# Four experts in a fixed first group, and rows gathered one step ahead, in a mixture-of-experts decoder step

## What was changed

Experts 0 to 3 form the first group, whatever their counts, with room for 96 rows each; the other 28 are sorted into the seven groups that follow, the largest of them left to the late blocks. The first group's gate matrices are loaded at the start of mixing instead of after the sorting. The gathers of the first three passes are issued at the end of `mix_and_route`, as soon as `token` is written. The loop's first gather is issued ahead of the last group's scatters, and each turn of the loop gathers the rows of the next, so one block more of slots is kept.

```diff
...
 PASSES = (3, 3, 3, 3, 3, 3, 2, 2)
+FIXED = STRIPS
 EXPERTS_IN = (4, 4, 4, 4, 4, 4, 4, 3)
...
 LATE_BLOCKS = 32
-SLOT_BLOCKS = STRIP_BLOCKS + LATE_BLOCKS
+SLOT_BLOCKS = STRIP_BLOCKS + LATE_BLOCKS + 1
 WEIGHT_COLS = KC * D_EXPERT
...
         self.order = sb("order", [1, EXPERTS], I32)
+        self.gathered = [nc.alloc_semaphore(f"ex_gathered{p}") for p in range(3)]
         self.weights_in = [[nc.alloc_semaphore(f"ex_weights_in{b}{h}") for h in range(2)] for b in range(2)]
 
+    def gather(self, gp, t, n, p):
+
+        gp.indirect_dma_start(out=t["mix"].w_out[:, p, :], out_offset=None, in_=t["h_ffn"],
+                              in_offset=bass.IndirectOffsetOnAxis(ap=self.token[:, n:n + 1], axis=0)).then_inc(self.gathered[p], 16)
+
     def experts_of(self, sp, g):
 
-        return [sp.value_load(self.order[0:1, 1 + STRIPS * g + j:2 + STRIPS * g + j], min_val=0, max_val=EXPERTS - 1) for j in range(EXPERTS_IN[g])]
+        if g == 0:
+            return range(FIXED)
+        first = 1 + STRIPS * (g - 1)
+        return [sp.value_load(self.order[0:1, first + j:first + j + 1], min_val=0, max_val=EXPERTS - 1) for j in range(EXPERTS_IN[g])]
 
...
             to = self.matrix[m % 2][:, j, :].rearrange("p (k n) -> p k n", k=rows)
-            sp.dma_start(to[:, at, :], t[name][bass.ds(e, 1), :, :].rearrange("e (p k) n -> p (e k) n", k=rows)[:, at, :]).then_inc(self.weights_in[m % 2][half], 16)
+            of_expert = t[name][e:e + 1, :, :] if isinstance(e, int) else t[name][bass.ds(e, 1), :, :]
+            sp.dma_start(to[:, at, :], of_expert.rearrange("e (p k) n -> p (e k) n", k=rows)[:, at, :]).then_inc(self.weights_in[m % 2][half], 16)
 
...
                 sp.dma_start(x[:, :], t["x_all"][0:P, :]).then_inc(x_in, 16)
+                for half in range(2):
+                    t["expert"].load_half(sp, t, 0, half, t["expert"].experts_of(sp, 0))
+
                 def finish(i):
...
 
-                sp.wait_ge(order_kept, 1)
-                first_group = t["expert"].experts_of(sp, 0)
-                for half in range(2):
-                    t["expert"].load_half(sp, t, 0, half, first_group)
                 sp.wait_ge(x_stored, 16 * TILES)
...
                 plan(v_.scalar_tensor_tensor(key_col[:, :], count_col, float(EXPERTS), expert_col, ALU.mult, ALU.subtract))
+                v_.tensor_scalar(key_row[:, 0:FIXED], iota[:, 0:FIXED], -1.0, -1e5, ALU.mult, ALU.add)
+                plan(v_.tensor_scalar(key_col[:, :], key_col[:, :], sorted_col, fixed_key, ALU.mult, ALU.add))
                 plan(v_.tensor_scalar(above[:, :], key_row[:, :], key_col[:, 0:1], None, ALU.is_gt))
...
                 plan(v_.tensor_reduce(in_group[:, :], group_steps[:, :], AX.X, ALU.add))
-                v_.tensor_scalar(few[:, :], in_group[:, :], 6.0, None, ALU.is_ge)
-                v_.tensor_scalar(fewest[:, :], in_group[:, :], 7.0, None, ALU.is_ge)
+                v_.tensor_scalar(few[:, :], in_group[:, :], 5.0, None, ALU.is_ge)
+                v_.tensor_scalar(fewest[:, :], in_group[:, :], 6.0, -3.0, ALU.is_ge, ALU.add)
                 plan(v_.scalar_tensor_tensor(within[:, :], in_group[:, :], -4.0, place[:, :], ALU.mult, ALU.add))
-                v_.tensor_scalar(table[:, 1:2], within[:, :], float(STRIP_ROWS), -float(STRIP_ROWS), ALU.mult, ALU.add)
-                v_.scalar_tensor_tensor(table[:, 0:1], in_group[:, :], 3.0, fewest[:, :], ALU.mult, ALU.subtract)
+                v_.tensor_scalar(within[:, :], within[:, :], float(STRIP_ROWS), -float(STRIP_ROWS), ALU.mult, ALU.add)
+                v_.scalar_tensor_tensor(base[:, :], in_group[:, :], 3.0, fewest[:, :], ALU.mult, ALU.subtract)
                 plan(v_.tensor_scalar(room[:, :], few[:, :], -32.0, 96.0, ALU.mult, ALU.add))
-                plan(v_.scalar_tensor_tensor(table[:, 2:3], first[:, :], -96.0, room[:, :], ALU.mult, ALU.add))
+                plan(v_.scalar_tensor_tensor(room[:, :], first[:, :], -96.0, room[:, :], ALU.mult, ALU.add))
+                v_.tensor_scalar(table[:, 0:1], base[:, :], sorted_col, None, ALU.mult)
+                v_.tensor_scalar(table[:, 1:2], within[:, :], sorted_col, fixed_row, ALU.mult, ALU.add)
+                plan(v_.tensor_scalar(table[:, 2:3], room[:, :], sorted_col, fixed_room, ALU.mult, ALU.add))
                 plan(v_.tensor_tensor(extra[:, :], count_col, table[:, 2:3], ALU.subtract))
...
                 dve.wait_ge(ordered, 1)
-                v_.tensor_copy(t["expert"].order[:, :], side[0:1, 0:EXPERTS]).then_inc(order_kept, 1)
+                v_.tensor_copy(t["expert"].order[:, :], side[0:1, 0:EXPERTS])
                 v_.tensor_reduce(late_of[:, :], extra_steps[:, :], AX.X, ALU.add).then_inc(late_counted, 1)
...
                 dve.wait_ge(sorted_out, 1)
-                v_.tensor_copy(t["expert"].token[:, :], router_bank[:, 0:SLOT_BLOCKS])
+                v_.tensor_copy(t["expert"].token[:, :], router_bank[:, 0:SLOT_BLOCKS]).then_inc(tokens_known, 1)
                 plan(v_.tensor_scalar(t["expert"].goal[:, :], router_bank[:, SLOT_BLOCKS:2 * SLOT_BLOCKS], spare[:, 0:1], None, ALU.add))
+
+            @block.gpsimd
+            def _(gp):
+                gp.wait_ge(h_stored, 16 * TILES)
+                gp.wait_ge(tokens_known, 1)
+                for p in range(PASSES[0]):
+                    t["expert"].gather(gp, t, p, p)
 
...
                 def gather(g, p):
-                    if g > 0:
-                        for u in range(2):
-                            gp.wait_ge(x_turned[u], nth(g - 1, p) + 1)
-                    gp.indirect_dma_start(out=x[p][:, :], out_offset=None, in_=t["h_ffn"],
-                                          in_offset=bass.IndirectOffsetOnAxis(ap=w.token[:, nth(g, p):nth(g, p) + 1], axis=0)).then_inc(gathered[p], 16)
+                    for u in range(2):
+                        gp.wait_ge(x_turned[u], nth(g - 1, p) + 1)
+                    w.gather(gp, t, nth(g, p), p)
 
...
 
-                for p in range(PASSES[0]):
-                    gather(0, p)
                 for p in range(PASSES[1]):
...
                 for g in range(GROUPS_OF_STRIPS):
+                    if g == GROUPS_OF_STRIPS - 1:
+                        gather(g + 1, 0)
                     for p in range(PASSES[g]):
...
                     for u in range(2):
-                        gp.wait_ge(x_turned[u], b + STRIPPED)
-                    gp.wait_ge(gathered[0], 16 * b + 16 * USES[0])
+                        gp.wait_ge(x_turned[u], b + (STRIPPED + 1))
                     carry(0)
-                    nc.gpsimd.tensor_copy(token_now[:, :], w.token[:, bass.ds(b + STRIPPED, 1)]).then_inc(token_copied, 1)
+                    nc.gpsimd.tensor_copy(token_now[:, :], w.token[:, bass.ds(b + (STRIPPED + 1), 1)]).then_inc(token_copied, 1)
                     gp.wait_ge(token_copied, b + 1)
...
                 gp.wait_ge(stored, count * 16 + 16 * STRIPPED)
+                gp.wait_ge(gathered[0], count * 16 + 16 * (USES[0] + 1))
 
...
     expert = np.arange(P) % EXPERTS
-    a["c_plan"] = np.concatenate([expert[:, None], np.arange(P)[:, None] // EXPERTS == np.arange(4)[None, :]], 1).astype(f)
+    fixed = expert < FIXED
+    a["c_plan"] = np.concatenate([expert[:, None], np.arange(P)[:, None] // EXPERTS == np.arange(4)[None, :], ~fixed[:, None],
+                                  (fixed * expert * STRIP_ROWS)[:, None], (fixed * PASSES[0] * STRIP_ROWS)[:, None], (fixed * (-1e5 - expert))[:, None]], 1).astype(f)
     a["c_earlier"] = (np.arange(EXPERTS)[:, None] < expert[None, :]).astype(f)
...
```

More of the change, by code:

```diff
@@ L1085, in __init__ @@
         self.real, self.spare = sb("real", [P, TILES]), sb("spare", [P, 1])
-        self.plan, self.earlier = sb("plan", [P, 1 + 4]), sb("earlier", [EXPERTS, P])
+        self.plan, self.earlier = sb("plan", [P, 1 + 4 + 4]), sb("earlier", [EXPERTS, P])
         self.loaded = nc.alloc_semaphore("mix_weights_in")
@@ L1371, in mix_and_route @@
         expert_col, quarter_of, earlier = m.plan[:, 0:1], m.plan[:, 1:5], m.earlier
+        sorted_col, fixed_row, fixed_room, fixed_key = (m.plan[:, n:n + 1] for n in range(5, 9))
         fours, hundreds = sb("fours", [P, 7]), sb("hundreds", [P, TILES])
@@ L1375, in mix_and_route @@
         few, fewest, first, within = sb("few", [P, 1]), sb("fewest", [P, 1]), sb("first", [P, 1]), sb("within", [P, 1])
-        room, extra, extra_steps, late_of, late_end = sb("room", [P, 1]), sb("extra", [P, 1]), sb("extra_steps", [P, TILES]), sb("late_of", [P, 1]), sb("late_end", [P, 1])
+        base, room, extra, extra_steps, late_of, late_end = sb("base", [P, 1]), sb("room", [P, 1]), sb("extra", [P, 1]), sb("extra_steps", [P, TILES]), sb("late_of", [P, 1]), sb("late_end", [P, 1])
         table, tables, passed = sb("table", [P, 4]), sb("tables", [P, 4, 4]), sb("passed", [EXPERTS, LATE_BLOCKS])
@@ L1402, in mix_and_route @@
         counted, planned, sorted_out = sem("counted"), sem("planned"), sem("sorted_out")
```

(4 more changed lines are left out.)

## The program it belongs to

```python
x = x + mix_output(o_a, o_b, g_a, g_b, w_out)       # RMSNorm of both halves, one projection 1024 x 1024
h = rmsnorm(x, norm_g)
g_idx = argmax(softmax(h @ w_rg + b_rg))            # one of 4 groups
top_p, top_i = top_k(softmax(e_logits[g_idx]), 2)   # two of its 8 experts
expert = g_idx * 8 + top_i
# each of the 32 experts, on the rows of its tokens:
y = (silu(h @ w_gate[e]) * (h @ w_up[e])) @ w_down[e]    # 1024 -> 512 -> 1024, f32
x = x + sum of gate * y over the two choices             # then the final RMSNorm
```

## Where the time went without the edit

| what | value |
|---|---|
| time, median of 3 runs | 1934.85 us (1934.57 to 1945.05) |
| time of the profiled execution | 1937.88 us |
| its span | 1936.1 us |
| TensorE busy | 1566.3 us, 81% |
| VectorE, ScalarE, GpSimd busy | 563.5, 419.4, 227.8 us |
| DMA, mean over the span | 265 GB/s, 513.61 MB |

### Profiler output for the unedited kernel

How to read it: one execution, slowest core, us unless ns; L and a number is a source line. 1 busy time by engine, 2 the same in 40 slices (tenths; PEclk the granted TensorE clock), 3 DMA queues, 4 the chain that set the end, 5 groups by cost and what they waited for, 6 DMA issues and landing times. The chain is left out here.

```text
span 1936.1 us, 28824 instructions
## 1 busy us (share of the span) xinstructions
PE 1566.3 (81%) x11257; PEld 774.3 (40%) x11257; DVE 563.5 (29%) x1698; ACT 419.4 (22%) x893; POOL 227.8 (12%) x280
## 2 busy tenths in 40 slices
PE   6699999599988768887556699839999999989640
PEld 3345445255544345555333355532333333322210
DVE  0222222266666412323222155530110011000016
ACT  1112112155555402222111134300100010000002
POOL 0001100000000056665000000000110010000000
PEclk9799999899999959999777899859999999999875
DMA  9598998432322089988399432278999999999738
GB/s 342 196 310 279 320 307 268 104 64 66 109 88 71 23 270 342 355 312 326 128 413 412 139 125 94 90 305 351 403 407 424 412 403 423 405 408 424 295 113 283
DMA packets 136677, 513.61 MB, mean 265 GB/s; under 512 B 24808, under 2 KB 65448, under 8 KB 106152
## 3 DMA queue, kind: packets, MB, share of 16 engines
q1 hardware_dynamic: 110664, 340.88, 46.9%
q0 software_dynamic: 23520, 166.48, 24.1%
q10 hardware_dynamic: 2384, 4.72, 0.7%
HBM read 462.91 MB, written 116.23 MB: 299 GB/s over the span
## 5 line engine op out<-in xcount | busy, mean ns | idle before, releaser
L405 PE MATMUL a_bank<-a_w_in,a_x_t 128*128 128x512 f32 (+1 forms) x576 | 232.7, 565 | 6.6 <-DVE a_x_t L337 5.9
L830 POOL DMA_INDIRECT lat_turned_pages<-cache_blocks,lat_block_index x128 | 121.3, 947 | 424.0 <-DVE lat_row_index L992 385.4
L1999 PE MATMUL ex_up_bank<-ex_matrix,ex_x_t 128*32 128x512 f32 x1376 | 156.0, 598 | 8.1 <-DMA ex_matrix<-w_up 8.1
L405 PEld LDWEIGHTS a_bank<-a_w_in,a_x_t 128*128 128x128 f32 x576 | 110.1, 192 | 124.0 <-issue 101.0
L1999 PE MATMUL ex_gate_bank<-ex_matrix,ex_x_t 128*32 128x512 f32 x1376 | 153.5, 595 | 0.0
L1517 PE MATMUL mix_bank<-mix_w_out,mix_o_t 128*128 128x512 f32 x288 | 127.6, 602 | 1.8 <-DVE mix_o_t L1694 1.0
L646 ACT ACTIVATE b_scores<-b_scores,b_low 128x256 f32<-128x256 f32 (+7 forms) x128 | 99.1, 775 | 127.2 <-DVE b_low L697 126.5
L891 PE MATMUL lat_sum_bank<-lat_rows,lat_probs_t 128*64 128x128 f32 x1024 | 72.4, 292 | 36.6 <-DVE lat_probs_t L1018 34.3
L598 PE MATMUL b_turn<-ident,b_scores 128*128 128x128 f32 x576 | 86.5, 280 | 15.5 <-ACT b_probs_t L655 10.9
L2024 PE MATMUL ex_gate_bank<-ex_matrix,ex_hidden_t 128*32 128x512 f32 x688 | 92.1, 595 | 2.8 <-DMA ex_matrix<-w_down 1.3
L2024 PE MATMUL ex_up_bank<-ex_matrix,ex_hidden_t 128*32 128x512 f32 x688 | 91.6, 592 | 0.0
(11 more groups left out here) (367 smaller groups left out, 1851.3 us busy)
## 6 DMA issues: line engine op xcount, KB each, us to landing
ex_matrix<-w_gate SPq DMA_DIRECT2D x62, 1024.0 KB, 9.2
ex_matrix<-w_up SPq DMA_DIRECT2D x62, 1024.0 KB, 12.1
ex_matrix<-w_down SPq DMA_DIRECT2D x62, 1024.0 KB, 12.4
sw_v_new<-state_sw_v POOLq DMA_DIRECT2D x32, 1020.0 KB, 15.3
sw_k_new<-state_sw_k POOLq DMA_DIRECT2D x32, 1020.0 KB, 17.9
win_k_t<-window_k_t SPq DMA_DIRECT2D x8, 2560.0 KB
win_v<-window_v SPq DMA_DIRECT2D x8, 2560.0 KB
com_y<-expert_rows SPq DMA_DIRECT2D x16, 512.0 KB, 6.7
```

The costliest lines, as they stand in the source:

```text
L405: last = mm(proj[n][:, 0:width], x_t[:, k, :], w_in[:, k, c0:c0 + width], start=(k == 0), stop=(k == KC - 1))
L830: gp.indirect_dma_start(out=turned_pages[s][b][:, d, :, :].rearrange("p a n -> p (a n)"), out_offset=None, in_=t["cache_blocks"], in_offse ...
L1999: last = mm(banks[p][strip(j), :], x_t[p][:, k, strip(j)], chunk(m, j, k, 0), start=(k == 0), stop=(k == KC - 1))
```

## Forecast, written ahead of the run

The prediction took TensorE's waits for row gathers, at the expert stage's start and in the loop, as the limit where the change acts: 1934.9 - 7 - 14 + 1.5, about 1915.5 us, range 1908 to 1925 us.

## On the chip

Run time stayed within half a per cent, down by 0.44%.

| | before | changed |
|---|---|---|
| time, median of 20 runs each | 1938.28 us (1933.5 to 1949.79) | 1929.46 us (1923.11 to 1940.53) |
| ratio, with its 95% interval | 1 | 0.9956 (0.9941 to 0.9971) |
| profiled execution: time, span | 1937.88, 1936.1 us | 1929.81, 1928.0 us |

The change makes the kernel 8.8 us faster (0.44%), where 19.4 us were predicted. The loop still runs once, so no second late block was made.

The account below looks back on a forecast made before the run.

Parts of the forecast that it names:

- The loop: In the loop of late blocks, TensorE's 11.44 us wait nearly goes, with some 2.7 us of slow gate matmuls: 14 us saved.
- The second tile of mixing: In mixing, 8.4 MB of matrices queue ahead of the second tile's `o` load for 20 us; tile ready near 1102 us: 1.5 us lost.
- the start of the experts: At the expert stage's start, TensorE's 10.71 us idle for the first gather shrinks: 7 us saved, the longer sort included.
- The first gate matmul: At the expert stage's start, early gathers land near 1292 us; first gate matmul near 1298 to 1300 us instead of 1305.96.
- The first matrices: At the expert stage's start, no TensorE wait is for them; early loading saves nothing itself, but takes 8.4 MB from the gathers' moment.
- The groups: After the first gate matmul, TensorE is 96 to 100% busy and loads follow its progress, so the 7 us gain carries unchanged.
- The strongest rival: In expert sorting, row counts outgrow their strips, forcing a second late block of about 30 us: near 1946 us; no separate chance given.

## Looking back

### Why the prediction was wrong

**The main cause.** All that the change gains comes from the loop, whose rows are gathered one step ahead, and the rest of the change takes 6 us of it back. With the loop's part alone the kernel took 1924.72 us, beside 1940.48 us for the kernel before on the same chip: 15.8 us faster. With everything but the loop's part it took 1943.21 us beside 1936.88: 6.3 us slower. The two add up to a gain of 9.5 us, and the whole change gained 8.8 (1938.28 to 1929.46 us).

I forecast 1915.5 us, and 14.0 us are missing to that. Of these, 3.4 come from the kernel before, whose median was 1934.9 us in the three runs that I started from and 1938.28 in all twenty. The other 10.6 are gain that did not come, and two terms of my sum hold nearly all of it: the second tile of mixing cost 5.7 us more than I put for it, and the start of the experts gave 5.2 us less.

**The loop: right.** I expected TensorE's wait for the gather in the loop of late blocks to go, and with it some slow matmuls, 14 us in all. From the last down matmul of the groups to the issue of the loop's scatter it took 41.9 us before, 28.8 us with the change, and 27.1 to 27.5 us in the five other kernels with the loop's part. (In the changed kernel's profiled execution the first four down matmuls of the loop took 3.8 us, with a granted clock of 0.54 from 1844.3 to 1848 us; before they took 2.1.) The 11.44 us of idle time went, and the 16 gate matmuls took 7.13 us instead of 9.73.

**The second tile of mixing: mis-sized, and the largest miss.** The gate matrices of the first group, 8.4 MB, were loaded at the start of mixing and so stood in the queue ahead of `o`, the rows that the second tile of 128 tokens starts from. I put 1.5 us for that, from 20 us for the matrices at 412 GB/s. The DMA engines needed until 25 us after the first was asked for, since they had the first tile's own 1 MB to bring in as well, and began at 315 and 371 GB/s. So the tile was ready 22.9 us after TensorE's first turn (1099.66 against 1076.79), where I had 19.3 and the kernel before 18.3. And I left out the clock: TensorE was idle for 4.24 us, the granted clock was 0.50 (1.2 GHz) from 1103 to 1107 us, and 32 matmuls that had taken 14.00 us took 16.80. That is 7.2 us by the third tile. In two other kernels with the same order it was 5.3 and 5.4 us there (the 32 matmuls took 15.4 and 15.5 us), and by the end of the sorting all three were 8.0 to 8.3 us behind the kernel before, of which 1.1 us is the longer sorting. With the same matrices asked for right behind that `o` the third tile came 38.4 us after the first turn instead of 45.4, and the time was 1922.69 us, ratio 0.9912 where the change has 0.9956. The Trainium skill says on its page "DMA: Bandwidth & Descriptors" (Two DMAs through the same engine are not ordered) that within one queue of one DMA engine the descriptors start in order. The trace agrees: an `o` asked for 7 us after the matrices could be used 19.5 us later, one asked for ahead of them after 3.4 us.

**The first gate matmul: right in kind, mis-sized.** The first three gathers fetch the rows of the first group of experts, and the change issues them ahead of the barrier that ends mixing. I expected them to land about when the expert stage begins, some 6 us after the list of tokens is written (near 1292 us, where the kernel before wrote it at 1285.94), and 7 us of gain with the longer sort inside it. The stage began 10.3 us after the list, at 1299.7 us, 1.7 us after the gathers had moved their data: issued at the end of a stage, they hold its end. With the gathers back in the next stage, the first up load went out 1.6 us after the token list instead of 10.3. From the token list to the first gate matmul the change took 16.0 us, before 20.0; the gathers went out 1.3 us sooner, and the three turns, 5.8 us in all, had no waits between them. The sort took 1.1 us more, and the matmuls that fill the lists another 1.1 us, so under 2 us were left of the 7.

Still the early gathers are right. I thought after the result that holding the stage's end was the loss, and that was wrong: with them issued in the stage, and the matrices out of the way of `o`, the kernel took 1929.81 us instead of 1922.69. There they run beside 8 MB of up matrices, and the first gate matmul comes 21 us after the token list. The same page of the Trainium skill (Issuing engines are not separate DMA queues) says that DMAs started by ScalarE, SyncE or GpSimd run on the same 16 DMA engines and interleave. The trace agrees: with the up load issued 0.7 us ahead of the first gather, TensorE could use the third gather's rows 17.1 us after the first was issued, while the three gathers alone had moved all their data in 7.6 us from that moment.

**The first matrices: right.** I said that no wait of TensorE was for the first gate matrices, so that loading them early saves nothing by itself. Asked for only after the sorting, with the group still fixed, the kernel took 1920.06 us beside 1936.88 us, ratio 0.9922 (0.9902 to 0.9943). I also said that the early load takes traffic away from the moment of the gathers. That brought nothing either: with the late load the first gate matmul came 16.1 us after the token list.

**The groups: not quite "unchanged".** I carried the gain through the groups without loss. The eight groups took 514.5 us before and 520.6 us with the change, with 11.9 us of waits for up matrices instead of 8.1. In the six kernels of the experiments they took 517.3 to 521.0 us, 517.9 with the loop's part alone. The up load going out 9 us sooner did not shorten them (521.0 us). These are single executions, and the timed medians do not show the difference: the other five stretches, added up, come within 2.0 us of the timed difference in all seven kernels (with the change -7.7 against -8.8 us, with the loop's part alone -15.0 against -15.8, with all but the loop's part +5.8 against +6.3), and with the groups added all seven come out 3.1 to 7.2 us too slow. So most of the 6.1 us is a short stretch of the kernel before in its one profiled execution; whether the change adds a microsecond or two stays open.

**The strongest rival did not come.** I named a second late block, with a time near 1946 us; the loop ran once.

### What to carry to other kernels

Before a large load is put into an earlier stage, look for the next small load that the engines will need from the same queue, and issue that one first: here 8 MB ahead of one tile's rows cost 7 us, and right behind them nothing that the traces show. If no engine ever waited for the data, leave the load where it is. Data for the next turn of a loop is best asked for while an engine is still busy: the loop, whose gather nothing overlapped, gave all the gain. Gathers issued ahead of the barrier between two stages, with no large load beside them, were worth 6 to 7 us against gathers beside the next stage's load, though they held the barrier.

### What the runs showed of the hardware

Gathers that GpSimd issues at the end of a stage hold the barrier: from the token list to the first load of the next stage it took 10.3 to 10.8 us in the four kernels with early gathers and 1.6 us in the two with the fixed group and no early gathers. (It took 4.0 us in the two whose first group is sorted; they read the order of the experts ahead of that load.) Which step of the stage's end waits was not tried.

Three gathers of 128 rows of 4 KB took 6 us by themselves, at 261 GB/s.

The 36 matmuls that fill the lists took 5.95 and 6.02 us in the two kernels with all experts sorted (one of them with the 110 columns of the changed kernel), and 7.08 to 7.33 us in the six with the first group fixed, also in the one that had the matrices in flight at that moment. The granted clock rose from 0.50 to 1.00 about 3.7 us after their start before, and about 5.9 us after it with the change; the idle time ahead of them was 8.5 us in both. Why it rose later stays open. The Trainium skill's page "TensorE: Matmul & The Clock Gate" (What's actually happening) says that the slow clock is the default state and that activity releases it, and so far the trace agrees.
